# A 12-sublayer decoder trunk: the norm's broadcast as split reduced-precision matmuls, and the convolution's filter and saved state at other places in the order of work

**Trace summary.** How to read it: one execution, slowest core, us unless ns; L and a number is a source line. 1 busy time by engine, 2 the same in 40 slices (tenths; PEclk the granted TensorE clock), 3 DMA queues, 4 the chain that set the end, 5 groups by cost and what they waited for, 6 DMA issues and landing times.

```text
span 2297.6 us, 42270 instructions
## 1 busy us (share of the span) xinstructions
PE 2189.2 (95%) x17645; PEld 2105.7 (92%) x17645; DVE 1454.0 (63%) x1727; ACT 941.4 (41%) x1111; POOL 149.3 (6%) x165
## 2 busy tenths in 40 slices
PE   7999999999999978899999999779999999999997
PEld 6999999999999945799999999469999999999997
DVE  5764877647655567376557645656664765687663
ACT  4434354444435335244344444324443444435432
POOL 3000010001001000010010001001000100101000
PEclk9999999999999979899999999989999999999998
DMA  6554545554553534245545554314555555454550
GB/s 210 183 189 160 178 140 187 183 194 129 183 200 136 171 119 138 102 150 180 201 140 188 176 194 159 136 42 135 191 179 170 159 178 185 156 184 149 183 193 29
DMA packets 286123, 370.80 MB, mean 161 GB/s; under 512 B 12247, under 2 KB 212360, under 8 KB 285924
## 3 DMA queue, kind: packets, MB, share of 16 engines
q1 hardware_dynamic: 282378, 364.57, 48.2%
q10 hardware_dynamic: 3610, 4.28, 0.5%
HBM read 364.87 MB, written 8.11 MB: 162 GB/s over the span
## 4 chain that ended last, share of the span: by engine, by line
PE 41%; DVE 11%; issue 10%; ACT 1%; POOL 0%; POOLq 0%; ACTq 0%; DVEq 0%
PE ps L1368 12%; PE ps L1370 12%; PE ps L1369 12%; DVE w_low_ring L851 2%; PE ps L1695 1%; DVE y L1342 1%; DVE x L1348 1%; PE ps L1608 1%; DVE probs L1118 1%; DVE kt_dec L1171 1%; PE ps L1598 1%; ACT w_high_ring L621 1%; PE ps L1565 1%; DVE y L961 1%; DVE small L1104 0%
## 5 line engine op out<-in xcount | busy, mean ns | idle before, releaser
L1368 PE MATMUL ps<-x_hi,w_high_ring 128*128 128x264 f32 x3112 | 889.2, 286 | 9.4 <-DVE w_low_ring L851 9.4
L851 DVE TENSOR_TENSOR w_low_ring<-wstage,w_high_ring 128x2048 fp32r<-128x2048 f32 x332 | 728.5, 2229 | 263.6 <-ACT w_high_ring L621 184.3
L1370 PE MATMUL ps<-x_hi,w_low_ring 128*128 128x264 f32 x3112 | 884.6, 284 | 0.0
L1369 PE MATMUL ps<-x_lo,w_high_ring 128*128 128x264 f32 x3112 | 883.6, 284 | 0.0
L1368 PEld LDWEIGHTS ps<-x_hi,w_high_ring 128*128 128x128 f32 x3112 | 586.3, 188 | 12.1 <-DVE w_low_ring L851 8.4
L1369 PEld LDWEIGHTS ps<-x_lo,w_high_ring 128*128 128x128 f32 x3112 | 587.8, 189 | 0.0
L1370 PEld LDWEIGHTS ps<-x_hi,w_low_ring 128*128 128x128 f32 x3112 | 586.7, 189 | 0.0
L1368 PE MATMUL ps<-h_hi,w_high_ring 128*128 128x264 f32 x1664 | 474.8, 285 | 6.6 <-issue 4.5
L1370 PE MATMUL ps<-h_hi,w_low_ring 128*128 128x264 f32 x1664 | 474.8, 285 | 0.0
L1369 PE MATMUL ps<-h_lo,w_high_ring 128*128 128x264 f32 x1664 | 473.2, 284 | 0.0
L621 ACT ACTIVATE w_high_ring<-wstage 128x2048 fp32r<-128x2048 f32 (+2 forms) x172 | 306.5, 1815 | 294.0 <-PE ps L1370 282.8
(11 more groups left out here) (284 smaller groups left out, 1842.3 us busy)
## 6 DMA issues: line engine op xcount, KB each, us to landing
wstage<-in_ffn_w_in_dram SPq DMA_DIRECT2D x352, 512.0 KB, 5.1
wstage<-in_ffn_w_out_dram SPq DMA_DIRECT2D x160, 512.0 KB, 4.8
wstage<-in_conv_w_in_dram SPq DMA_DIRECT2D x48, 512.0 KB, 4.8
wstage<-in_nsa_w_in_dram SPq DMA_DIRECT2D x20, 512.0 KB, 4.8
wstage<-in_ffn_w_out_dram SPq DMA_DIRECT2D x32, 256.0 KB, 3.4
wstage<-in_conv_w_out_dram SPq DMA_DIRECT2D x16, 512.0 KB, 4.7
wstage<-in_cache_nsa_dram SPq DMA_DIRECT2D x16, 512.0 KB, 4.3
wstage<-in_diff_w_in_dram SPq DMA_DIRECT2D x16, 512.0 KB, 5.1
```

The lines of the kernel that those rows point to most:

```text
L851: V.tensor_tensor(w_low_ring[:, u % RING, 0:n, 0:cols], wstage[:, stage_of["w", u] % RING, 0:n, 0:cols], w_high_ring[:, u % RING, 0:n, 0:c ...
L1368: MM(out, wh, hi, start=first, stop=False)
L1369: MM(out, wh, lo, start=False, stop=False)
L1370: return MM(out, wl, hi, start=False, stop=last)
```

**Old kernel.**

- median of 3 runs: 2299.39 us (2298.34 to 2299.71)
- the profiled execution: 2299.39 us, span 2297.6 us
- TensorE matmul, weight load: busy 2189.2 us (95%), 2105.7 us (92%)
- VectorE: 1454.0 us (63%)
- ScalarE: 941.4 us (41%)
- GpSimd: 149.3 us (6%)
- mean granted TensorE clock: 0.983 of full speed
- HBM traffic: 162 GB/s over the span

**Computes.**

```python
for i in range(DEPTH):
    xp = half_ffn(xp, g[0], g[1], ffn_w_in[i, 0], ffn_w_out[i, 0])
    ...
    hp, hs = rms_norm(xp, g[2]), rms_norm(xs, g[2])
    if kind == 0:
        yp, st = short_conv(hp, zero_buf, conv_w_in[j], conv_w[j], conv_w_out[j])
        conv_p.append(st)
    ...
    xp = xp + rms_norm(yp, g[3])
    xs = xs + rms_norm(ys, g[3])
    xp = half_ffn(xp, g[4], g[5], ffn_w_in[i, 1], ffn_w_out[i, 1])
```

**Change tried.**

- After the power, GpSimd copies `rs` to a rounded high part `rs_hi` (type float32r) and subtracts for the low part `rs_lo`, each waiting for the step before. `norm_bcast` multiplies both with an identity of the same type, six matmuls that accumulate instead of three float32 transposes. The identity's copy is one more GpSimd instruction at the start.
- Warming matmuls around the output norm's broadcast: 12 ahead and 10 behind, instead of 10 and 12.
- The convolution's product and filter run right behind the drain of their group, ahead of the weight splits that used to come between.
- The saved state is turned by TensorE behind the output norm's broadcast and the second run of warming matmuls, and ScalarE copies it behind the last tiles of the output, ahead of the next sublayer's input.

```diff
--- before.py
+++ after.py
@@ -172,6 +172,7 @@
         sum_post = place("sum_post", [P, T])
         r_pre = place("r_pre", [P, T])
         ident = place("ident", [P, P])
+        ident_r = place("ident_r", [P, P], F32R)
         ident_b = place("ident_b", [P, P], BF16)
         causal = place("causal", [P, P], BF16)
         gains = place("gains", [P, gain_rows])
@@ -189,6 +190,8 @@
         mean_col = place("mean_col", [P, 2])
         var = place("var", [P, 3])
         rs = place("rs", [P, 3])
+        rs_hi = place("rs_hi", [P, 3], F32R)
+        rs_lo = place("rs_lo", [P, 3], F32R)
         minus_half = place("minus_half", [P, 32])
         pages = place("pages", [1, 16], I32)
         conv_tok = place("conv_tok", [18, D_MODEL], at=cursor[0])
@@ -531,6 +534,7 @@
 
             pool.wait_ge(ident_ready, 1)
             copy(ident_b[:, :], ident[:, :])
+            copy(ident_r[:, :], ident[:, :])
 
             select(tmp[:, 0, 0:P], [[-1, P]], ALU.is_ge, NEG, 0, 1)
             copy(causal[:, :], tmp[:, 0, 0:P])
@@ -603,6 +607,11 @@
 
                 pool.wait_ge(var_ready, 2 * norm + 2)
                 nc.gpsimd.tensor_tensor(rs[:, :], var[:, :], minus_half[:, 0:3], ALU.pow).then_inc(rs_ready, 1)
+                pool.wait_ge(rs_ready, 3 * norm + 1)
+                nc.gpsimd.tensor_copy(rs_hi[:, :], rs[:, :]).then_inc(rs_ready, 1)
+                pool.wait_ge(rs_ready, 3 * norm + 2)
+                nc.gpsimd.tensor_tensor(rs_lo[:, :], rs[:, :], rs_hi[:, :].bitcast(F32), ALU.subtract)\
+                    .then_inc(rs_ready, 1)
 
 
         @block.scalar
@@ -809,16 +818,6 @@
                 nc.scalar.activation(sq[:, 0:GT, :], gset(g), ACT.Square).then_inc(y_squared, 1)
                 g = s.outs[1]
                 split_to(min(g.end + 2, n_units))
-                if s.kind == "conv":
-
-                    act.wait_ge(conv_turned, s.conv + 1)
-                    b = 4 * s.outs[0].set
-                    nc.scalar.activation(conv_tok[:, :].rearrange("p (a n) -> p a n", a=2), ps[0:18, b:b + 2, :],
-                                         ACT.Copy).then_inc(conv_copied, 1)
-                    act.wait_ge(conv_copied, s.conv + 1)
-                    store(act.dma_start(new_conv_prompt[s.conv, 0], conv_tok[0:2, :]), conv_stored, "conv_stored")
-                    store(act.dma_start(new_conv_sample[s.conv].rearrange("b s n -> (b s) n"), conv_tok[2:18, :]),
-                          conv_stored, "conv_stored")
                 for tile in range(GT):
                     if tile < GT - 1:
                         act.wait_ge(tile_done, (GT - 1) * s.i + tile + 1)
@@ -829,6 +828,16 @@
                         act.wait_ge(psum_drained, g.index)
                     nc.scalar.activation(y[:, GT + tile, :], gset(g)[:, tile, :], ACT.Copy)\
                         .then_inc(y_copied if tile < GT - 1 else psum_drained, 1)
+                if s.kind == "conv":
+
+                    act.wait_ge(conv_turned, s.conv + 1)
+                    b = 4 * s.outs[0].set
+                    nc.scalar.activation(conv_tok[:, :].rearrange("p (a n) -> p a n", a=2), ps[0:18, b:b + 2, :],
+                                         ACT.Copy).then_inc(conv_copied, 1)
+                    act.wait_ge(conv_copied, s.conv + 1)
+                    store(act.dma_start(new_conv_prompt[s.conv, 0], conv_tok[0:2, :]), conv_stored, "conv_stored")
+                    store(act.dma_start(new_conv_sample[s.conv].rearrange("b s n -> (b s) n"), conv_tok[2:18, :]),
+                          conv_stored, "conv_stored")
                 if s.i + 1 < len(subs):
                     new_x(subs[s.i + 1])
 
@@ -939,7 +948,7 @@
                 V.tensor_copy(conv_state[:, :, :], ps[:, 6, 0:256].rearrange("p (c r) -> p c r", c=NC))\
                     .then_inc(init_copied, 1)
                 dve.wait_ge(small_loaded, 128)
-                dve.wait_ge(consts_ready, 6)
+                dve.wait_ge(consts_ready, 7)
                 V.tensor_tensor(lam_p[:, :, :], lam_in[:, 0:4:2, :], lam_in[:, 1:4:2, :], ALU.mult).then_inc(lam_summed, 1)
                 dve.wait_ge(lam_summed, 1)
                 V.tensor_reduce(lam_s, lam_p[:, :, :], AX_X, ALU.add).then_inc(lam_summed, 1)
@@ -960,24 +969,6 @@
                     for j in (1, 2):
                         chain(V.scalar_tensor_tensor(out=dst, in0=taps[j], scalar=conv_tap(s, j, c), in1=dst,
                                                      op0=ALU.mult, op1=ALU.add), conv_step)
-
-            def convolve(s, g):
-
-
-                c = 2 * g.n
-                chain(V.tensor_tensor(u_prompt[:, c:c + 2, 2:SEQ + 2], gate_t[:, :, 0:SEQ], up_t[:, :, 0:SEQ],
-                                      ALU.mult), conv_step)
-                chain(V.tensor_tensor(u_sample[:, c:c + 2, 2, :], gate_t[:, :, SEQ:T], up_t[:, :, SEQ:T],
-                                      ALU.mult), conv_step)
-                conv_filter(s, c)
-                conv_filter(s, c + 1)
-                if g.n == 3:
-
-                    if s.conv:
-                        dve.wait_ge(conv_turned, s.conv)
-                    chain(V.tensor_copy(conv_new[:, :, 0:2], u_prompt[:, :, SEQ:SEQ + 2]), conv_step)
-                    V.tensor_copy(conv_new[:, :, 2:18].rearrange("p c (b s) -> p c s b", s=2),
-                                  u_sample[:, :, 1:3, :]).then_inc(conv_gathered, 1)
 
             def drain(s, g):
 
@@ -1000,6 +991,20 @@
                     chain(V.tensor_tensor(gate_t, view[:, 0:2, :], b3(r_pre[:, :], 2), ALU.mult), conv_step)
                     V.tensor_tensor(up_t, view[:, 2:4, :], b3(r_pre[:, :], 2), ALU.mult).then_inc(psum_drained, 1)
                     dve.wait_ge(psum_drained, g.index + 1)
+                    c = 2 * g.n
+                    chain(V.tensor_tensor(u_prompt[:, c:c + 2, 2:SEQ + 2], gate_t[:, :, 0:SEQ], up_t[:, :, 0:SEQ],
+                                          ALU.mult), conv_step)
+                    chain(V.tensor_tensor(u_sample[:, c:c + 2, 2, :], gate_t[:, :, SEQ:T], up_t[:, :, SEQ:T],
+                                          ALU.mult), conv_step)
+                    conv_filter(s, c)
+                    conv_filter(s, c + 1)
+                    if g.n == 3:
+
+                        if s.conv:
+                            dve.wait_ge(conv_turned, s.conv)
+                        chain(V.tensor_copy(conv_new[:, :, 0:2], u_prompt[:, :, SEQ:SEQ + 2]), conv_step)
+                        V.tensor_copy(conv_new[:, :, 2:18].rearrange("p c (b s) -> p c s b", s=2),
+                                      u_sample[:, :, 1:3, :]).then_inc(conv_gathered, 1)
                 elif g.kind == "conv_b":
                     c = 4 * (g.n - 4)
                     if g.n > 4:
@@ -1314,8 +1319,6 @@
                     drain(s, s.ins[0])
                     for g in s.ins[1:]:
                         split_to(g.end + 2)
-                        if s.kind == "conv" and g.n <= 4:
-                            convolve(s, s.ins[g.n - 1])
                         drain(s, g)
                 if s.cache_units:
                     attend(s)
@@ -1392,10 +1395,14 @@
 
             def norm_bcast(norm):
 
-                pe.wait_ge(rs_ready, norm + 1)
+                pe.wait_ge(rs_ready, 3 * (norm + 1))
                 b = norm_bank(norm)
                 for tt, (t0, n) in enumerate(TOK):
-                    mm = TR(ps[:, b, 8 + t0:8 + t0 + n], rs[0:n, tt:tt + 1].broadcast_to([n, P]), ident[0:n, 0:n])
+                    out = ps[:, b, 8 + t0:8 + t0 + n]
+                    MM(out, rs_hi[0:n, tt:tt + 1].broadcast_to([n, P]), ident_r[0:n, 0:n], start=(tt == 0), stop=False,
+                       skip_group_check=True)
+                    mm = MM(out, rs_lo[0:n, tt:tt + 1].broadcast_to([n, P]), ident_r[0:n, 0:n], start=False, stop=True,
+                            skip_group_check=True)
                 mm.then_inc(bcast_done, 1)
 
             def second_units(s, g):
@@ -1466,7 +1473,7 @@
             pe.wait_ge(x_updated, 1)
             turn_x(NC - 1)
             pe.wait_ge(x_updated, NC)
-            pe.wait_ge(consts_ready, 6)
+            pe.wait_ge(consts_ready, 7)
 
             def turn_small():
 
@@ -1744,16 +1751,6 @@
                     pe.wait_ge(sub_rs, 2)
                     MM(ps[:, 6, 64:128], s_nmx[0][0:64, :].broadcast_to([64, P]), ident[0:64, 0:64], start=True, stop=True)\
                         .then_inc(sub_bcast, 1)
-
-            def turn_conv(s):
-
-
-                pe.wait_ge(conv_gathered, s.conv + 1)
-                pe.wait_ge(psum_drained, s.outs[0].index + 1)
-                b = 4 * s.outs[0].set
-                for c in range(NC):
-                    mm = TR(ps[0:18, b + c // 4, P * (c % 4):P * (c % 4) + P], conv_new[:, c, :], ident[:, :])
-                mm.then_inc(conv_turned, 1)
 
             for s in subs:
                 g0, g1 = s.ins[0], s.ins[1]
@@ -1809,18 +1806,23 @@
                                               c == 0, c == n_chunks - 1)
```

(15 more changed lines are left out.)

**Predicted.** TensorE was taken to bound nearly the whole span. Norms 5.4 us plus 2 x (1.3 for the filter + 1.8 for the saved state) gave 11.6 us, shaded by 0.6 us: 2310.4 us, between 2305 and 2316 us.

**Effect.** Run time went up by 1.2%.

The kernel after the change takes 2327.78 us, median of 4 runs (2323.76 to 2332.39), against 2299.28 us: 28.5 us slower, ratio 1.0124 with the interval 1.0106 to 1.0141. The prediction had the sign, but forecast 2310.4 us, 11.1 us more than before, with a range of 2305 to 2316 us; the measured time lies above that range.

What follows compares the result with a forecast made beforehand.

Steps and rivals of the forecast that it cites:

- the sign: Whole kernel: slower, chance 0.89, against 0.07 for within 0.2% and 0.04 for faster.
- Mechanism of the output norm: Twelve norms ending a sublayer: everything waits for two dependent GpSimd steps, 0.22 us each; 12 x 0.45 = 5.4 us.
- The step that failed first: Norm's broadcast: six new matmuls take the 0.57 us of the three transposes.
- The second failed step: The twelve other norms stand behind other matmuls, which hide the change; no cost.
- The filter: Convolution ahead of weight splits: TensorE stalls 2.6 us, about half given back, +1.3 us per sublayer.
- The saved state: End of convolution sublayer: transposes and copy move behind the broadcast, delaying the next input; +1.8 us per sublayer.
- The term 2.7: Next sublayer's input after a convolution starts some 2.7 us later, before 0.9 us of transposes is taken off.
- The strongest way to the other side: Six matmuls in half the 0.57 us pay for GpSimd's steps, convolution delays vanish in slack: 2299 us, no change.

**Why the prediction's sign was right and its size wrong.**

The measured outcome is +28.5 us, against a predicted +11.1. Its main cause is the norm's broadcast, the spreading of the norm's factor `rs` over the partitions: with this part alone (two more GpSimd steps, and six matmuls in place of three transposes) the kernel took 14.7 us more than before. The saved state moved alone cost 7.9 us, the filter moved alone 4.6 us; the three add up to 27.2 us. The prediction had put them at 5.4, 3.6 and 2.6 us, and took 0.6 us off because the new matmuls might be shorter; they were the term that it missed most.

- **Mechanism of the output norm: right. Size: half.** The prediction gave GpSimd's two extra steps 0.45 us at each output norm and the matmuls nothing; measured were 0.91 us. The trace shows 0.52 us for the steps: each runs 0.19 to 0.20 us and the next one, or the next engine, starts 0.05 to 0.08 us behind. So that term was near. In a kernel that had only these two steps added the transition from output to input norm grew by exactly this, 16.09 to 16.61 us.
- **The step that failed first: the six new matmuls were put at the price of the three transposes.** They take 0.97 us where the three took 0.57. Their starts stand mostly 0.11 to 0.12 us apart with 128 columns each (223.11, 223.22, 223.34), and the main stream's stand 0.12 us apart with 264 columns. Halving the columns does not halve the step, and twice the number of instructions is what counts. This agrees with the Trainium skill, "TensorE: Matmul & The Clock Gate", section "Back-to-back issue gap", by which the weight load and the matmul together set the spacing. Its figure of about 81 ns for 128 columns is under the 110 to 120 ns of this trace; the trace decides.
- **The second failed step: the input norms were said to hide it all, standing behind other matmuls.** GpSimd's steps are hidden there: with them alone a feed-forward stage kept its 184.96 us. The exception is the very first input norm, where TensorE waits 0.49 us for them. The matmuls are not hidden: TensorE is the bound of that stage, and three more instructions in its stream lengthen it, 184.93 to 185.26 us. Five of the seven feed-forward stages compared show 0.33 to 0.35 us. The two behind a convolution show 0.03 us, because there the moved state gives 0.3 us back: with it alone they were 0.29 and 0.30 us shorter. "Behind other matmuls" hides the wait for a value but not work of the engine that bounds.
- **The filter: near where the clock holds.** The prediction gave 1.3 us for each convolution, from a TensorE wait of 2.6 us; moved alone the filter cost 1.47 and 1.43 us in the profiled execution, out of a wait of 2.9 us. It missed that such a wait can be followed by a stretch at half clock. The kernel after has one behind the first of its two 2.9 us waits, at 254 us, and that convolution stage grew by 1.5 us more than the other. The runs with the filter alone spread from 2301.05 to 2307.38 us.
- **The saved state: order of steps right, price half.** The prediction gave 1.8 us for each sublayer: 2.7 us later less 0.9 us. Moved alone it cost 3.6 and 3.4 us by the stages: the transition from output to input norm grew by 4.70 and 4.63 us, the output group gave back 0.80 and 0.90, and the feed-forward stage behind 0.3. The term 2.7 was the mis-sized one. From power to the next input's first high part 2.58 us had passed before (323.33 to 325.91) and 5.79 us now (322.65 to 328.44), so 3.2 us. On top of that the granted clock was 0.50, 1.2 of 2.4 GHz, behind TensorE's idle 2.4 us, in four transitions out of four. With 18 matmuls put into the wait the clock stayed at 1.00 and the transition was 1.3 us shorter. With the whole change the transitions grew by 5.32 and 5.25 us, 0.3 us less than the norm's 0.91 and 0.95 and the state's 4.70 and 4.63 together; two warming matmuls fewer stand ahead of the state's transposes there.
- **The clock was no term of the sum at all.** Outside the attention sublayers and the end, the kernel before kept full clock once it had reached it in the first sublayer. The change put three stretches at half clock into the profiled execution. The Trainium skill, "TensorE: Matmul & The Clock Gate", section "What's actually happening", calls the throttled state the default and says that activity releases it; the filled wait here agrees. Four runs of the kernel after lie between 2323.76 and 2332.39 us, nine of the kernel before between 2297.33 and 2300.79; that the half-clock stretches bring this spread is likely and was not shown.
- **The strongest way to the other side did not come.** It needed the six matmuls in half the 0.57 us; they took 0.97.

What stays open: in the sparse attention, which the change leaves as it is but for two norms, the stage took 241.02 us before and 243.37 us after, yet 238.86 with the norm's part alone and 243.09 with the filter alone, at mean clocks of 0.91, 0.90, 0.92 and 0.90. Whether the change shifts that on average, or each execution draws it anew, these single traces do not tell. A spread of this size would also cover that the filter's two stages grew by 2.9 us where its kernel took 4.6 us more, and that the matmuls in the wait of the saved state, which saved 1.9 us in the stages around it, saved nothing in the total.

**What to carry to other kernels.**

Where a tiny result is handed from engine to engine while everything waits, count the hand-overs and the instructions, and not only the columns: two GpSimd steps and six small matmuls in place of three transposes cost 0.9 us here, at each of twelve output norms. An instruction added to the engine that bounds a stage is paid even where nobody waits for its result. Before work is moved to a transition between stages, look at which engine starts the next stage and at how long TensorE would then stand idle: the price can come twice, as the wait and as half clock behind it.

**What the hardware showed that was not expected.**

- Idle waits of 2.4 us of TensorE were followed by half clock four times out of four; longer waits, of 2.9 us in the middle of the dense stream, were followed by it once out of four (at 254 us in the kernel after, not in its second convolution, nor in either with the filter moved alone). So the length of the wait alone does not decide it. Ahead of the 2.4 us stand eight small float32 transposes, 1.04 us long; whether they make the difference no run here shows.
- The weight load of a float32 transpose is recorded with 0.13 us against 0.19 us for a float32r matmul of the same width, yet per instruction the transpose was not the cheaper one: three of them held the stream 0.51 us (221.59 to the next matmul at 222.10), six matmuls 0.90 us (222.95 to 223.85), 0.17 against 0.15 us each.
